# Five engines' orders and the PSUM pairs made anew in the first part and the mixer of a hybrid decoder layer on eight cores

## The chip, the cores and the metric

The kernel runs on one Trainium2 chip (trn2) with the same program on all 8 cores. Each core computes one half of one of the four sequences. The metric is the device time of the slowest core in microseconds (us), lower is better.

The engines are named as the profile names them: PE is TensorE (its matmuls; PEld its weight loads), DVE is VectorE, ACT is ScalarE, POOL is GpSimd, SP is SyncE, which only issues transfers.

## The reference

One decoder layer over x of shape (4, 8192, 1024), in three sub-layers, each wrapped as x + RMSNorm(f(RMSNorm(x))):

```python
z = h @ w_in                        # 1: token mixer
q_a, k_a, v_a, q_h, f_h, i_h, g_h = split(z)
attn = sliding_window_sink_attention(q_a, k_a, v_a, sinks)   # window 128, 8 query heads on 2
rec = hgrn2_group(q_h, f_h, i_h, g_h, lower_bounds, norm_w)  # gated recurrence, 4 heads of 128x128 state
m = concatenate([attn, rec]) @ w_out
c = memory_cross_attention(h, mem_n, wq, wk, wv, wo)         # 2: 4 heads into 256 memory tokens
y = conv_ffn(h, w_up, conv_w, conv_b, w_down)                # 3: up to 2x2816, width-3 causal conv, GeGLU, down
```

The recurrence is S = S * f + k v with q read out against S, so a core that holds the second half of a sequence needs the state at its start.

## The kernel before

**Stages.** The first part goes over 15 pairs of 128-token blocks (pairs 0 to 14) ahead of the core's own tokens and builds only the recurrence's state: norm, the projections f and i, and an accumulation into PSUM bank 7. Beside it the cross-attention weights are folded with the memory tokens (fk, fwk into wK; fv, fvw into wV) and the mixer's weights are loaded in fp32 and cast. The mixer goes over pairs 15 to 31: all six projections, attention, recurrence, and for each of its 33 blocks (31 to 63) the output projection wo, the folded cross-attention cs and vw, with two post norms. The feed-forward part (FFN) runs over 8 groups of 512 tokens: 22 steps up, then 4 down; from its second group on its order comes from formulas that the change doesn't touch.

**Steps.** Each engine goes through its own list of steps in a fixed order and waits at each step for semaphores that others raise. A step is named kind.pair or kind.block. Where a step waits, all that stands behind it in its engine's list waits too. The orders are written out by hand as text tables, one for each engine (`ORDER`, read in `build_program`); behind a PE step stands the first PSUM bank of the pair of banks that it writes (`s.31.0:6` takes banks 6 and 7). `before` is made from the same table: a PE step waits until the last reader of its banks is done.

The steps that the prediction speaks of:

- PE: n0t (16 transposes of two normed blocks, L671), mmt (the memory's, L683), f, qh, qa (32 matmuls of 256 columns, L697), i, g (16 of 512, L726), kv (L708, L711), ktt (transposes of kt, L676), sacc (state, L735), a (scores of the recurrence, L751), u (L744), o (its output, L760/L761), s (attention scores, 2 matmuls, L772/L773), pv (L785/L786), wo, cs, vw (16 of 512, L804), fk and fv (L811), fwk (L818), fvw (L826), n2t, uph, up (L842), dn (L853).
- ACT: n0q (square sums of x, L898), n0e (evicts n0t to hT, L907), kte (ktok, L912), th/tq/tg (tanh, L922, L967, L971), ln (L929 in the first part, L938 in the mixer), pw, en, ep (exp, L944, L952, L955), ie (L1000), ex (attention exp, L1017), pq0/pq1 (square sums after wo and vw, L1023), n1q (L1030), ce (cross-attention exp, L1035), fvwe (L1046). Tanh and ln are in different table sets, so going from one to the other issues ACT_TABLE_LOAD (L865).
- DVE: n0h (L1123), sc (casts the staged weights, L1156), fg (L1163), scan (the cumulative sum of log f, L1170/L1172), sub, kt (L1194), qt, am, tn, rec, pm0/padd0 and pm1/padd1 (post norm and residual, L1290, L1296), n1h, mxx, crc, cp.
- POOL: the small pow steps of all norms (L1389, L1392), the attention masks pm (L1487/L1489), frl (four loads of folded weights with cast, L1495), wc (33 casts of FFN weights from HBM to HBM, L1499/L1502).
- SP: xl and xm (load x blocks), stl (staged weights), ml (memory), n0x, kx, mx, n1x, cx (DMA transposes of normed x, kt, mix and the two hc tiles), xs, upl (FFN up weights; upl.0 waits for all of wc and for the last projections), n2l.

A chain of pair s in the first part: f, th, fg, ln, scan, pw, kt, ktt, kte, sacc. A chain of block b in the mixer: wo, pq0, the norm on POOL, pm0, padd0, n1q, n1h, n1x, cs, mxx, ce, cp, cx, vw. tT and hc are double buffered, so wo of block b+2 waits for vw of block b.

Of the kernel before, what the change touches and what calls it, by code (L numbers as in the profile page):

```python
# [85 lines left out]
f.13:4 fvw.2:0 fvw.3:2 fvw.4:4 fvw.5:0 fvw.6:2 f.14:4 ktt.12:6 i.13:0 sacc.12 ktt.13:6 i.14:2 sacc.13 fvw.7:0
qh.15:4 f.15:2 ktt.14:6 g.15:0 sacc.14 i.15:2 qa.15:0 kv.15:2 s.31.0:0 a.15:2 qh.16:4 s.31.1:6 f.16:0 u.15:2
qa.16:4 kv.16:0 o.15:2 g.16:4 i.16:0 pv.31.0:6 pv.31.1 s.32.0:0 s.32.1:2 qh.17:0 pv.32.0:2 pv.32.1 f.17:4
wo.31:2 a.16:4 s.33.0:6 u.16:0 s.33.1:4 qa.17:6 o.16:2 g.17:4 i.17:0 cs.31:6 kv.17:0 pv.33.0:2 pv.33.1 s.34.0:0
wo.32:4 s.34.1:6 qh.18:0 vw.31:2 u.17:4 a.17:6 pv.34.0:0 pv.34.1 f.18:6 s.35.0:2 wo.33:6 cs.32:0 o.17:2 s.35.1:4  # L90
# [35 lines left out]
kte.7 n0q.20 th.8 n0q.21 th.9 ln.8 ie.8 ln.9 n0q.22 pw.8 n0q.23 n0e.10 pw.9 kte.8 ie.9 kte.9 n0q.24 th.10 n0q.25
th.11 ln.10 ie.10 ln.11 pw.10 n0q.26 n0q.27 kte.10 fve.0 pw.11 ie.11 th.12 kte.11 ie.12 fve.1 n0q.28 n0q.29
fvwe.0 fvwe.1 th.13 fvwe.2 ln.12 ln.13 n0q.30 fvwe.3 pw.12 fvwe.4 n0q.31 pw.13 fvwe.5 fvwe.6 kte.12 th.14 ie.13
kte.13 ln.14 n0q.32 ie.14 n0q.33 pw.14 tq.15 fvwe.7 th.15 kte.14 tg.15 ln.15 ie.15 n0q.34 en.15 w.15 qae.15
ep.15 sb.30 ke.15 n0q.35 ex.31.0 tq.16 ex.31.1 th.16 n0q.36 sb.31 qae.16 n0q.37 osq.15 ke.16 tg.16 ln.16 ie.16  # L130
ex.32.0 ex.32.1 n0q.38 n0q.39 tq.17 en.16 w.16 ep.16 sb.32 th.17 pq0.31 ex.33.0 ex.33.1 sb.33 n1q.31 osq.16
qae.17 tg.17 ln.17 ie.17 ke.17 ce.31 en.17 w.17 ex.34.0 n0q.40 pq0.32 ep.17 sb.34 ex.34.1 tq.18 n0q.41 pq1.31
n1q.32 sb.35 th.18 ex.35.0 pq0.33 osq.17 ce.32 n1q.33 ex.35.1 tg.18 ln.18 ie.18 qae.18 pq1.32 en.18 w.18 ce.33
pq0.34 ep.18 sb.36 ke.18 tq.19 n1q.34 ex.36.0 ex.36.1 th.19 n0q.42 n0q.43 pq1.33 sb.37 ce.34 pq0.35 osq.18 tg.19
ln.19 n1q.35 ie.19 pq1.34 ex.37.0 ex.37.1 en.19 qae.19 w.19 ep.19 ke.19 sb.38 n0q.44 ce.35 pq0.36 n0q.45 ex.38.0
ex.38.1 n1q.36 sb.39 tq.20 th.20 pq1.35 ce.36 pq0.37 osq.19 tg.20 ln.20 n1q.37 ie.20 pq1.36 ex.39.0 ex.39.1
en.20 qae.20 w.20 ep.20 sb.40 ke.20 ce.37 pq0.38 n0q.46 n0q.47 ex.40.0 n1q.38 sb.41 pq1.37 ex.40.1 tq.21 pq0.39
osq.20 ce.38 n1q.39 th.21 tg.21 ie.21 ln.21 pq1.38 ce.39 pq0.40 en.21 w.21 ex.41.0 ex.41.1 qae.21 ep.21 n1q.40
sb.42 ke.21 tq.22 n0q.48 pq1.39 n0q.49 ce.40 pq0.41 sb.43 ex.42.0 ex.42.1 th.22 n1q.41 osq.21 tg.22 ln.22 pq1.40
ce.41 en.22 w.22 ie.22 pq0.42 ep.22 sb.44 ex.43.0 ex.43.1 qae.22 ke.22 n1q.42 sb.45 pq1.41 ex.44.0 ex.44.1  # L140
n0q.50 n0q.51 tq.23 ce.42 pq0.43 osq.22 th.23 n1q.43 tg.23 ln.23 pq1.42 ie.23 en.23 w.23 pq0.44 ep.23 sb.46
ex.45.0 ex.45.1 ce.43 n1q.44 qae.23 sb.47 ke.23 ex.46.0 ex.46.1 n0q.52 n0q.53 tq.24 pq1.43 ce.44 th.24 pq0.45
osq.23 pq1.44 n1q.45 tg.24 ln.24 ie.24 ex.47.0 ex.47.1 qae.24 en.24 pq0.46 w.24 ep.24 sb.48 ke.24 ce.45 n1q.46
tq.25 ex.48.0 sb.49 n0q.54 ex.48.1 n0q.55 pq1.45 ce.46 th.25 pq0.47 osq.24 tg.25 ln.25 n1q.47 pq1.46 ie.25
ex.49.0 ex.49.1 qae.25 en.25 w.25 ep.25 ce.47 pq0.48 sb.50 ke.25 ex.50.0 ex.50.1 n1q.48 sb.51 n0q.56 tq.26
# [1525 lines left out]
```

How the kernel before makes its waits and increments, by code:

```python
    def tensor_engine(pe):  # L657
        mm = pe.matmul
        for key in st.order["pe"]:
            kind, s = key[0], key[1]
            for reader in before.get(key, ()):
                pe.wait_ge(*at(*reader))
            u = U(key) if key in bank and kind not in ONE else None
            if kind == "n0t":
                pe.wait_ge(*at("n0h", 2 * s))
                pe.wait_ge(*at("n0h", 2 * s + 1))
                pe.wait_ge(*at("cdve", 0))
                ub = UB(key).rearrange("p (b k t) -> p b k t", b=2, k=8)
                for b in range(2):
                    for k in range(8):
                        ins = pe.transpose(ub[:, b, k, :], h0[b][:, k * 128:(k + 1) * 128], ident)
            elif kind == "ktt":
                pe.wait_ge(*at("kt", s))
                ub = UB(key)
                for i in range(8):
                    ins = pe.transpose(ub[:, i * 128:(i + 1) * 128], kt[:, i * 128:(i + 1) * 128], ident)
            elif kind == "mmt":
                pe.wait_ge(*at("mh", 1))
                pe.wait_ge(*at("cdve", 0))
                ub = UB(key).rearrange("p (b k t) -> p b k t", b=2, k=8)
                for b in range(2):
                    for k in range(8):
                        ins = pe.transpose(ub[:, b, k, :], mh[b][:, k * 128:(k + 1) * 128], ident)
            elif kind in ("f", "qh", "qa"):
                if s < PX:
                    pe.wait_ge(*at("n0e", s))
                else:
                    pe.wait_ge(*hx(2 * s))
```

## Time and profile before

| what | us |
|---|---|
| median of 3 runs | 2038.37 |
| runs | 2034.93 to 2320.04 |
| the profiled execution's own time | 2041.78 |
| its span, slowest core (core 1) | 2040.2 |
| spans of the 8 cores | 2017.0 to 2040.2 |
| granted clock of the 8 cores, share of full | 0.972 to 0.979 |

The profiled execution lies 3.4 us above the median; 1.6 us of its time lie outside the span. Times in a trace count from the span's start, on core 1.

### The profile page before, as it was taken

The numbers are of one execution on the slowest core, as the hardware profiler recorded it, in microseconds if no ns is written. First come the engines' busy times: TensorE is split into PE (matmuls) and PEld (weight loads), VectorE is DVE, ScalarE is ACT, GpSimd is POOL, SyncE is SP. The second block draws the span as 40 slices with busy tenths as digits, with TensorE's granted clock in tenths as the row PEclk, the third lists the DMA queues.
The fourth block names the chain that finished last, engine by engine and source line by source line (L and its number), as shares of the span: only waits on it lengthen the run. The fifth ranks groups of instructions, "written<-read, shape, count | busy, mean of one in ns | idle before, by whom it ended". The sixth has DMA issues, their size and how long they took to land.

```text
span 2040.2 us, 37438 instructions; the slowest of 8 cores (2017.0 to 2040.2 us)
## 1 busy us (share of the span) xinstructions
PE 1882.2 (92%) x11364; PEld 1005.4 (49%) x11364; DVE 1468.2 (72%) x2265; ACT 1123.1 (55%) x1910; POOL 553.7 (27%) x1285
## 2 busy tenths in 40 slices
...
GB/s 251 186 125 177 227 134 120 135 130 144 141 133 131 140 129 125 141 114 105 78 186 176 228 63 83 63 83 43 103 12 104 32 104 42 73 73 53 93 1 62
DMA packets 246292, 231.73 MB, mean 114 GB/s; under 512 B 201792, under 2 KB 202048, under 8 KB 245568
## 3 DMA queue, kind: packets, MB, share of 16 engines
...
q8 instruction: 96, 1.57, 0.3%
...
## 4 chain that ended last, share of the span: by engine, by line
PE 76%; DMA 7%; issue 5%; DVE 4%; ACT 4%; POOL 2%; SPq 1%; DVEq 0%; ACTq 0%; POOLq 0%
PE ps L842 29%; PE ps L853 15%; PE ps L804 12%; PE ps L697 9%; PE ps L726 6%; DMA tT_sb<-hc_sb 2%; DMA tT_sb<-mix_sb 2%; DMA fr_sb<-wfold 1%; DMA X_sb<-xall 1%; ACT L865 1%; ACT P_sb L1017 1%; DMA ktok_sb<-kt_sb 1%; POOL P_sb L1487 1%; POOL sm_sb L1389 1%; POOL sm_sb L1392 1%
## 5 line engine op out<-in xcount | busy, mean ns | idle before, releaser
L842 PE MATMUL ps<-h2T_sb,upw_sb 128*128 128x512 bf16 x2816 | 611.3, 379 | 3.0 <-DVE h2T_sb L1336 1.3
L842 PEld LDWEIGHTS ps<-h2T_sb,upw_sb 128*128 128x128 bf16 x2816 | 274.6, 98 | 332.7 <-issue 3.2
L853 PE MATMUL ps<-dnw_sb,aT_sb 128*128 128x512 bf16 x1408 | 305.2, 379 | 0.0
L1389 POOL TENSOR_SCALAR sm_sb<-sm_sb 128x1 f32<-128x1 f32 x230 | 72.7, 316 | 849.5 <-ACT junk_sb L1091 272.8
L1071 ACT ACTIVATE cb_sb<-ps,vecs_sb 128x512 f32<-128x512 f32 x352 | 254.5, 774 | 31.1 <-PE ps L842 29.4
L1344 DVE SCALAR_TENSOR_TENSOR cb_sb<-ps,vecs_sb,cb_sb 128x511 f32<-128x511 f32 x352 | 246.9, 742 | 21.3 <-ACT uh_sb L1078 10.0
L1354 DVE SCALAR_TENSOR_TENSOR cb_sb<-ps,vecs_sb,cb_sb 128x510 f32<-128x510 f32 x352 | 245.6, 738 | 0.0
L853 PEld LDWEIGHTS ps<-dnw_sb,aT_sb 128*128 128x128 bf16 x1408 | 137.8, 98 | 166.1
L1392 POOL TENSOR_TENSOR sm_sb<-sm_sb 128x1 f32<-128x1 f32 x230 | 152.4, 663 | 35.1 <-POOL sm_sb L1389 8.0
L1084 ACT ACTIVATE cb_sb<-cb_sb 128x512 f32<-128x512 f32 x176 | 110.8, 630 | 71.3 <-DVE cb_sb L1354 70.8
L1091 ACT ACTIVATE junk_sb<-ps 128x1024 bf16<-128x1024 f32 x32 | 32.7, 1023 | 200.3 <-PE ps L853 200.2
L1379 DVE SCALAR_TENSOR_TENSOR ftmp_sb<-ps,sm_sb,wbf_sb 128x1024 f32<-128x1024 f32 x32 | 41.1, 1284 | 138.9 <-POOL sm_sb L1392 138.8
L804 PE MATMUL ps<-wO_sb,tT_sb 128*128 128x512 bf16 x528 | 125.3, 392 | 16.3 <-DMA tT_sb<-mix_sb 15.2
L1290 DVE SCALAR_TENSOR_TENSOR tmp_sb<-ps,sm_sb,wb_sb 128x1024 f32<-128x1024 f32 x66 | 84.5, 1281 | 77.3 <-POOL sm_sb L1392 77.1
L804 PE MATMUL ps<-wV_sb,tT_sb 128*128 128x512 bf16 x528 | 128.4, 399 | 11.5 <-DMA tT_sb<-hc_sb 8.6
L1517 POOL TENSOR_TENSOR hal_sb<-uh_sb,vecs_sb 128x4 f32<-128x4 f32 x176 | 43.5, 251 | 327.1 <-ACT uh_sb L1078 284.8
L804 PE MATMUL ps<-wK_sb,tT_sb 128*128 128x512 bf16 x528 | 122.5, 386 | 10.1 <-DMA tT_sb<-hc_sb 10.1
L1372 DVE TENSOR_TENSOR aT_sb<-cb_sb 128x512 bf16<-128x512 f32 x176 | 119.8, 681 | 8.3 <-ACT cb_sb L1084 8.3
L697 PE MATMUL ps<-hT_sb,wA_sb 128*128 128x256 bf16 x1024 | 120.1, 277 | 5.5 <-ACT hT_sb L907 2.3
L726 PE MATMUL ps<-wA_sb,hT_sb 128*128 128x512 bf16 x512 | 121.2, 392 | 0.4 <-DVE mix_sb L1257 0.4
L1078 ACT ACTIVATE uh_sb<-ps 128x4 f32<-128x4 f32 x176 | 30.3, 172 | 150.9 <-PE ps L842 150.2
L697 PEld LDWEIGHTS ps<-hT_sb,wA_sb 128*128 128x128 bf16 x1024 | 100.0, 99 | 23.1 <-issue 10.4
...
## 6 DMA issues: line engine op xcount, KB each, us to landing
X_sb<-xall SPq DMA_DIRECT2D x97, 512.0 KB, 5.1
x2d<-X_sb SPq DMA_DIRECT2D x33, 512.0 KB, 3.6
xn_sb<-x2d SPq DMA_DIRECT2D x33, 512.0 KB, 4.8
xr_sb<-x2d SPq DMA_DIRECT2D x32, 512.0 KB, 3.8
out<-xr_sb SPq DMA_DIRECT2D x32, 512.0 KB, 2.6
stg_sb<-wst SPq DMA_DIRECT2D x24, 512.0 KB, 9.3
upb<-wup POOLq DMA_DIRECT2D x22, 512.0 KB, 6.4
upw_sb<-upb SPq DMA_DIRECT2D x22, 512.0 KB, 5.4
```

The costliest lines, as they stand in the source:

```text
L697: ins = mm(u[:, c * 256:(c + 1) * 256], w_[:, k, c0 + c * 128:c0 + (c + 1) * 128], hT[s % 2][:, k, :], start=k == 0, stop=k == 7)
L726: ins = mm(u[:, b * 512:(b + 1) * 512], hT[s % 2][:, k, b * 128:(b + 1) * 128], w_[:, k, 512:1024], start=k == 0, stop=k == 7)
L804: ins = mm(u[:, n * 512:(n + 1) * 512], tT[s % 2][:, k, :], w_[:, k, n * 512:(n + 1) * 512], start=k == 0, stop=k == 7)
L842: ins = mm(u[:, 512 * v:512 * v + 512], upw[:, j, v * 1024 + k * 128:v * 1024 + (k + 1) * 128], h2T[:, k, :], start=k == 0, stop=k == 7)
L853: ins = mm(u[:, n * 512:(n + 1) * 512], aT[:, j, i * 128:(i + 1) * 128], dnw[:, j, n * 512:(n + 1) * 512], start=j == 0, stop=j == NJ - 1)
L1071: ins = A(out=cb[n % 3][:, v, :], in_=U(("up", s, j))[:, v * 512:(v + 1) * 512], func=AF.Identity, bias=vecs[:, V_CB + 2 * j + v:V_CB + 2 ...
L1084: ins = A(out=cb[n % 3][:, 0, :], in_=cb[n % 3][:, 0, :], func=AF.Gelu_apprx_tanh)
L1344: ins = dve.scalar_tensor_tensor(cb[n % 3][:, v, 1:512], U(("up", s, j))[:, v * 512:v * 512 + 511], vecs[:, V_CW + 44 + 2 * j + v:V_CW + 4 ...
L1354: ins = dve.scalar_tensor_tensor(cb[n % 3][:, v, 2:512], U(("up", s, j))[:, v * 512:v * 512 + 510], vecs[:, V_CW + 2 * j + v:V_CW + 1 + 2 ...
L1372: ins = dve.tensor_tensor(aT[:, j, :], cb[n % 3][:, 0, :], cb[n % 3][:, 1, :], ALU.mult)
L1389: return pool.tensor_scalar(out_, in_, scale, eps, ALU.mult, ALU.add)
L1392: return pool.tensor_tensor(out_, in_, nhalf[:, 0:in_.shape[1]], ALU.pow)
```

## The change

Only the text of the five tables changes. Every step of a table is still there, once (525 PE, 680 ACT, 834 DVE, 661 POOL and 352 SP steps); their order within each engine and the PSUM banks behind PE steps are new. No instruction, shape, buffer or wait rule changes, though waits that follow from an order (the last reader of a bank, the last use of hT or tmp, the ACT table loads) follow the new one. The core of the diff:

```diff
     "pe": """
-n0t.0:0 n0t.1:0 f.0:0 f.1:2 i.0:0 n0t.2:2 ktt.0:6 i.1:0 sacc.0 n0t.3:2 ktt.1:6 f.2:4 f.3:0 sacc.1 i.2:2 mmt.0:0
-n0t.4:4 fk.0:0 ktt.2:6 i.3:2 sacc.2 n0t.5:0 ktt.3:6 f.4:2 sacc.3 f.5:0 i.4:2 n0t.6:0 fk.1:4 ktt.4:6 i.5:2 sacc.4
-n0t.7:0 ktt.5:6 f.6:2 sacc.5 f.7:0 i.6:2 n0t.8:0 fwk.0:4 fwk.1:2 fwk.2:4 ktt.6:6 i.7:0 sacc.6 n0t.9:2 ktt.7:6
+mmt.0:0 n0t.0:2 n0t.1:4 f.0:0 f.1:2 i.0:4 n0t.2:0 fk.0:2 ktt.0:6 f.2:0 sacc.0 i.1:4 n0t.3:2 ktt.1:6 fk.1:0 f.3:4
+sacc.1 i.2:2 n0t.4:0 ktt.2:6 f.4:4 sacc.2 i.3:2 n0t.5:0 fwk.0:4 fwk.1:2 ktt.3:6 f.5:0 sacc.3 i.4:4 n0t.6:2 fwk.2:0
...
     "act": """
-cact.0 cact.1 cact.2 n0q.0 cact.3 n0q.1 n0e.0 n0q.2 n0q.3 n0e.1 n0q.4 n0q.5 th.0 th.1 ln.0 ie.0 ln.1 n0q.6 pw.0
-n0q.7 n0e.2 kte.0 pw.1 mq.0 mq.1 n0e.3 ie.1 kte.1 th.2 n0q.8 th.3 n0q.9 ln.2 ie.2 ln.3 n0q.10 pw.2 n0q.11 n0e.4
-pw.3 kte.2 fke.0 ie.3 n0e.5 kte.3 n0q.12 th.4 n0q.13 th.5 ln.4 ie.4 ln.5 n0q.14 pw.4 n0q.15 n0e.6 kte.4 pw.5
+cact.0 cact.1 cact.2 cact.3 n0q.0 mq.0 mq.1 n0q.1 n0e.0 n0q.2 n0q.3 n0e.1 n0q.4 n0q.5 th.0 th.1 ln.0 ln.1 n0e.2 pw.0
+n0q.6 ie.0 n0q.7 pw.1 fke.0 kte.0 th.2 ie.1 kte.1 n0e.3 n0q.8 n0q.9 fke.1 ln.2 th.3 pw.2 ie.2 n0e.4 n0q.10 kte.2
+n0q.11 ln.3 th.4 pw.3 ie.3 n0e.5 n0q.12 kte.3 ln.4 n0q.13 th.5 pw.4 ie.4 ln.5 n0q.14 n0e.6 kte.4 pw.5 n0q.15 th.6
...
     "sp": """
-xl.0 xl.1 stl.0 stl.1 stl.2 stl.3 xl.2 xl.3 stl.4 stl.5 stl.6 stl.7 xl.4 xl.5 xl.6 xl.7 ml.0 ml.1 xl.8 stl.8
+xl.0 stl.0 ml.0 ml.1 stl.1 xl.1 stl.2 stl.3 xl.2 xl.3 xl.4 xl.5 stl.4 stl.5 xl.6 stl.6 xl.7 stl.7 xl.8 xl.9 stl.8
...
-n1x.59 xs.58 xm.61 cx.59 upl.0 n1x.60 kx.31 upl.1 mx.61 upl.2 xs.59 upl.3 xm.62 upl.4 cx.60 n2l.-1 n2l.0 upl.5
-n1x.61 upl.6 mx.62 upl.7 xs.60 n2l.1 upl.8 n2l.2 xm.63 upl.9 cx.61 n2l.3 upl.10 n1x.62 mx.63 xs.61 upl.11 cx.62
+n1x.57 xs.56 xm.59 kx.30 cx.57 n1x.58 mx.59 xs.57 cx.58 xm.60 mx.60 n1x.59 xs.58 xm.61 kx.31 cx.59 upl.0 upl.1
+n1x.60 upl.2 upl.3 upl.4 upl.5 mx.61 upl.6 upl.7 upl.8 upl.9 upl.10 xs.59 cx.60 n2l.-1 n2l.0 xm.62 n1x.61 n2l.1
...
```

In the first part the old ACT table has two tanh steps side by side and then two ln steps (th.4, th.5, ln.4, ln.5); the new one has them in turn for each pair (ln.3, th.4, ln.4, th.5). Counted by the rule in `scalar_engine`, the two tables issue 53 and 66 table loads beside the first one, 16 and 28 of them for th and ln of pairs 0 to 14. In the mixer the new ACT table mostly has ln right behind th (`th.18 ex.35.0 ln.18`), where the old one has some steps between.

## Rows read from the trace of the kernel before

**Rows 1.** The page: its head, and busy time of each engine
```profile
span 2040.2 us, 37438 instructions; the slowest of 8 cores (2017.0 to 2040.2 us)
...
PE 1882.2 (92%) x11364; PEld 1005.4 (49%) x11364; DVE 1468.2 (72%) x2265; ACT 1123.1 (55%) x1910; POOL 553.7 (27%) x1285
```

**Rows 2.** Windows by stage, core 1: busy us (instructions), clock, DMA share, GB/s
```profile
0.00:88.00 88.00, 53.72 (x441) 39.64 (x442) 41.86 (x59) 56.31 (x68) 22.88 (x46) 0.94 0.95 241
88.00:232.00 144.00, 125.29 (x967) 86.53 (x966) 84.13 (x106) 109.83 (x124) 34.24 (x54) 0.93 0.66 148
232.00:1102.00 870.00, 775.61 (x5497) 456.28 (x5494) 604.23 (x908) 495.67 (x867) 314.63 (x557) 0.96 0.66 136
1102.00:1193.00 91.00, 88.61 (x578) 42.84 (x579) 77.09 (x135) 51.86 (x109) 25.07 (x108) 1.00 0.51 165
1193.00:2040.00 847.00, 838.94 (x3887) 380.14 (x3885) 660.87 (x1061) 409.45 (x745) 156.90 (x522) 1.00 0.21 65
```

**Rows 3.** The chain that ended last: start us, us, what; three of its pieces
```profile
369.11 3.49 PE ps L697 x32
...
455.29 3.47 PE ps L804 x16
...
537.12 5.15 PE ps L804 x16
```

**Rows 4.** Timeline of PE in the first part: start, length, instruction, [idle before <- releaser]
```profile
28.53 8.67 PE L697 MATMUL ps<-hT_sb,wA_sb 128*128 128x256 bf16 x64 [2.33 <-ACT hT_sb L907]
...
55.28 7.15 PE L697 MATMUL ps<-hT_sb,wA_sb 128*128 128x256 bf16 x64
...
83.13 3.65 PE L697 MATMUL ps<-hT_sb,wA_sb 128*128 128x256 bf16 x32
...
227.06 3.66 PE L697 MATMUL ps<-hT_sb,wB_sb 128*128 128x256 bf16 x32
```

**Rows 5.** DMA issues of the first 60 us: count, KB each, median us to landing
```profile
DMA packets 4953, 15.55 MB, mean 259 GB/s; under 512 B 443, under 2 KB 699, under 8 KB 4948
...
X_sb<-xall SPq DMA_DIRECT2D x14, 512.0 KB, 16.9
...
fr_sb<-wfold POOLq DMA_DIRECT2D x1, 2048.0 KB, 34.6
```

**Rows 6.** Timeline of POOL: the first load of folded weights
```profile
22.44 1.16 POOL L1495 DMA_DIRECT2D fr_sb<-wfold  x1
```

**Rows 7.** A group of ACT in 88 to 232 us: busy, mean ns, idle before <- releaser
```profile
L865 ACT ACT_TABLE_LOAD x12 | 15.4, 1283 | 0.2
```

**Rows 8.** Waits of PE in 230 to 1102 us: total us, times, longest
```profile
PE ps L804 <- DMA tT_sb<-hc_sb: 18.7, 11, 4.3
PE ps L804 <- DMA tT_sb<-mix_sb: 15.2, 5, 7.9
```

**Rows 9.** Timeline of PE: cs and then vw of block 58
```profile
995.47 3.61 PE L804 MATMUL ps<-wK_sb,tT_sb 128*128 128x512 bf16 x16 [1.15 <-DMA tT_sb<-hc_sb]
...
1007.41 3.62 PE L804 MATMUL ps<-wV_sb,tT_sb 128*128 128x512 bf16 x16
```

**Rows 10.** Timeline of PE: wo and then cs of block 55
```profile
908.16 3.62 PE L804 MATMUL ps<-wO_sb,tT_sb 128*128 128x512 bf16 x16
...
924.62 3.62 PE L804 MATMUL ps<-wK_sb,tT_sb 128*128 128x512 bf16 x16
```

**Rows 11.** Groups of PE, DVE and ACT in 232 to 1102 us, columns as above
```profile
L1172 DVE TENSOR_TENSOR_SCAN Lt_sb<-rmask_sb,Lt_sb 128x1024 f32<-128x1024 bf16 x17 | 38.9, 2287 | 24.3 <-ACT Lt_sb L938 24.3
...
L772 PE MATMUL ps<-qa_sb,Kr_sb 64*128 64x512 bf16 x66 | 20.5, 384 | 27.7 <-ACT P_sb L1017 9.3 <-DVE tmp_sb L1290 6.1 <-DVE Am_sb L1217 4.6
...
L938 ACT ACTIVATE Lt_sb<-Ft_sb 128x1024 f32<-128x1024 f32 x17 | 18.0, 1057 | 0.2
```

**Rows 12.** Timeline of SP's DMA queue at the end of the mixer
```profile
1036.91 0.33 SPq L1603 DMA_DIRECT2D upw_sb<-upb  x1
1037.38 1.22 SPq L1567 DMA_TRANSPOSE tT_sb<-hc_sb  x1
```

More of the change, by code:

```diff
@@ L86 @@
[L86 to L90, printed above, removed]
@@ L120 @@
+uph.16:4 up.0.14:6 uph.17:4 uph.18:0 up.0.15:4 uph.19:0 uph.20:2 up.0.16:0 uph.21:2 up.0.17:6 up.0.18:2 up.0.19:4
+up.0.20:0 up.0.21:6
 """,
     "act": """
-cact.0 cact.1 cact.2 n0q.0 cact.3 n0q.1 n0e.0 n0q.2 n0q.3 n0e.1 n0q.4 n0q.5 th.0 th.1 ln.0 ie.0 ln.1 n0q.6 pw.0
-n0q.7 n0e.2 kte.0 pw.1 mq.0 mq.1 n0e.3 ie.1 kte.1 th.2 n0q.8 th.3 n0q.9 ln.2 ie.2 ln.3 n0q.10 pw.2 n0q.11 n0e.4
-pw.3 kte.2 fke.0 ie.3 n0e.5 kte.3 n0q.12 th.4 n0q.13 th.5 ln.4 ie.4 ln.5 n0q.14 pw.4 n0q.15 n0e.6 kte.4 pw.5
-fke.1 ie.5 n0e.7 kte.5 n0q.16 th.6 n0q.17 th.7 ln.6 ie.6 ln.7 n0q.18 pw.6 n0q.19 n0e.8 pw.7 kte.6 ie.7 n0e.9
@@ L126 @@
[L126 to L145, printed above, removed]
@@ new lines @@
+ie.5 n0e.7 n0q.16 kte.5 ln.6 n0q.17 th.7 pw.6 ie.6 n0e.8 n0q.18 n0q.19 ln.7 fve.0 kte.6 th.8 pw.7 fve.1 ln.8 ie.7
+n0e.9 pw.8 kte.7 n0q.20 n0q.21 th.9 fvwe.0 fvwe.1 ln.9 ie.8 n0e.10 n0q.22 n0q.23 fvwe.2 kte.8 fvwe.3 pw.9 th.10 ie.9
+fvwe.4 ln.10 n0q.24 kte.9 n0q.25 pw.10 fvwe.5 th.11 fvwe.6 ie.10 kte.10 fvwe.7 ln.11 n0q.26 n0q.27 ie.11 pw.11 th.12
+kte.11 n0q.28 ln.12 n0q.29 ie.12 pw.12 th.13 kte.12 ln.13 n0q.30 n0q.31 pw.13 ie.13 th.14 kte.13 n0q.32 ln.14 ie.14
+n0q.33 pw.14 n0q.34 tq.15 th.15 kte.14 n0q.35 ln.15 tg.15 ie.15 ke.15 en.15 w.15 ep.15 qae.15 sb.30 tq.16 n0q.36
@@ new lines @@
+ex.31.0 n0q.37 ex.31.1 th.16 ln.16 qae.16 sb.31 ke.16 osq.15 en.16 ie.16 tg.16 ex.32.0 ep.16 ex.32.1 n0q.38 tq.17
+n0q.39 th.17 w.16 sb.32 pq0.31 ex.33.0 ln.17 ex.33.1 n1q.31 ke.17 sb.33 qae.17 osq.16 en.17 w.17 ie.17 ep.17 sb.34
+tg.17 ce.31 tq.18 ex.34.0 ex.34.1 n0q.40 n0q.41 th.18 ex.35.0 ln.18 pq0.32 pq1.31 ex.35.1 n1q.32 sb.35 pq0.33 osq.17
+en.18 w.18 ep.18 tg.18 n1q.33 ie.18 sb.36 ce.32 qae.18 ke.18 n0q.42 ce.33 n0q.43 pq1.32 tq.19 pq0.34 ex.36.0 th.19
+ex.36.1 n1q.34 ln.19 pq1.33 ex.37.0 sb.37 pq0.35 osq.18 en.19 w.19 ep.19 tg.19 n1q.35 ce.34 ie.19 ex.37.1 sb.38
@@ new lines @@
+qae.19 ke.19 n0q.44 pq1.34 n0q.45 ce.35 pq0.36 sb.39 th.20 ex.38.0 n1q.36 ln.20 ex.38.1 tq.20 pq1.35 ex.39.0 en.20
+ep.20 ce.36 pq0.37 w.20 osq.19 sb.40 ie.20 n1q.37 ex.39.1 tg.20 qae.20 pq1.36 ce.37 ke.20 pq0.38 n0q.46 ex.40.0
+n0q.47 sb.41 n1q.38 pq1.37 ex.40.1 th.21 ln.21 tq.21 pq0.39 en.21 osq.20 n1q.39 ce.38 tg.21 w.21 ie.21 ex.41.0
+ex.41.1 ep.21 sb.42 pq1.38 ce.39 qae.21 pq0.40 ke.21 n1q.40 tq.22 n0q.48 n0q.49 pq1.39 ex.42.0 th.22 sb.43 ex.42.1
+ce.40 ln.22 pq0.41 osq.21 tg.22 n1q.41 pq1.40 en.22 ie.22 w.22 ex.43.0 ex.43.1 ep.22 qae.22 sb.44 ke.22 ce.41 pq0.42
```

326 lines of the change are left out of this document (165 added, 161 removed).

## The prediction

> **What bounds the kernel now.** The page comes first: PE is busy for 92% of the 2040.2 us span, far ahead of DVE [rows 1]. The windows by stage come next and say where the other 8% lies [rows 2]. From 1193 us to the end PE is busy for 838.94 of 847 us: there the FFN runs back to back, its order comes mostly from formulas, and nothing can be gained or lost. All that the change can move lies before. PE stands idle for 34.3 us of the first 88, 18.7 from 88 to 232 (rest of the first part), 94.4 from 232 to 1102 (the mixer) and 2.4 in the 91 us after it.
>
> Busy time hides some loss. In the chain of waits 32 matmuls of 256 columns take 3.49 us and 16 of 512 columns 3.47 us, but 16 of the same 512 columns take 5.15 us behind a wait [rows 3], so after pauses PE works slower for a while; the granted clock of these stages is 0.93 to 0.96 against 1.00 in the FFN [rows 2]. I counted the PE table with the full-speed durations of such rows: 155.1 us of work stand ahead of the mixer's first step (qh.15) and 738 us from there to the first up step. They took 227.1 us [rows 4] and, to 1102.6 us, 875.5. So 72 us are lost in the first part (28.5 of them before f.0 can start) and 137 in the mixer. The new tables hold the same PE work, so the question is how much of these 209 us of loss remains.
>
> **The start.** f.0 needs X0 to X3 normed and all of stl.0 to stl.7 cast. In SP's old order stl.7 is the 12th load; in the new one it is the 18th, since ml.0, ml.1 and xl.4 to xl.7 have gone ahead. The first 60 us move 15.55 MB at 259 GB/s [rows 5], 2 us for each load of 0.5 MB. f.0 began at 28.53 us [rows 4]; six loads more are about 12 us. Little of it stays, because the old PE stood idle behind f.1 anyway and came to f.2 only at 55.28 [rows 4]. In the new order f.2 stands behind fk.0, which needs the first folded weight. That load is issued behind the norm of X3, now the 10th load and not the 8th, 4 us later; it took 34.6 us in the crowd of loads [rows 5]. Old issue at 22.4 us [rows 6] plus 4 plus 34.6 is 61, or 52 if it takes 25.2, the median of all four such loads. Thus f.2 starts 2 to 12 us late. Against that mmt and both fk are then done, where the old order still waits for them. f.4, at 83.1 before [rows 4], has 1.7 us less work ahead of it (38.9 for 40.6). I take 4 us late at f.4, bounds 0 and 12.
>
> **The first part, and ACT in it.** From 88 to 232 us ACT is busy for 109.83 of 144 us [rows 2], with 12 table loads of 1283 ns [rows 7]. The new table has th and ln in turn for each pair, so between th.4 and tq.15 it issues 22: 10 x 1.283 = 12.8 us more. Six steps net that stood ahead of th.4 now stand behind it (n0e.5, ie.3, kte.3, pw.3, two n0q and fvwe.7, less fke.1): 7.4 us. So ACT has 130 us of work (109.8 + 12.8 + 7.4) for a stretch that took 144. If ACT idles for the same share as before, 76% busy, the stretch takes 170 us, 26 more; if it idles for only 10 us, it takes 140, 4 less. The new order has something that helps: PE work between f and ktt of a pair is 15.1 us in the mean where it was 12.9, for a chain whose shortest time in the trace is 13 us, and the fvw steps no longer stand right behind their load. The casts of stl.12 to stl.31 have also come ahead, onto a DVE busy for 84.13 of 144 us [rows 2]. With ACT as the fullest engine here, I take a busy share of 86%, 152 us: 8 us more. The mixer would start at 239 us.
>
> The Trainium skill (ScalarE: Activation LUTs, What ACT_TABLE_LOAD costs, and the rule in Table sets: the hidden batching unit to group calls by set) puts a switch at about 2.66 us, as a drain of 1.38 us follows the load, and speaks against this order. By that figure, an estimate, 10 more switches would be 26.6 us and the stretch at 86% busy 168 us, 16 more than I take: the second rival's side. In this trace a load's 1283 ns are all that separates the two steps around it [rows 7], so the sum stays with 12.8.
>
> **The mixer.** PE waits here for tT that DMA transposes bring, 33.9 us in 16 waits [rows 8], and at s (L772) for a free pair of banks or its operands, 27.7 us [rows 11]. I counted in both tables how much PE work stands between a step and the one that follows from it, against the shortest gap in the trace. From cs to vw that is 8.3 us: cs.58 ends 3.61 behind 995.47 and vw.58 starts at 1007.41 [rows 9]. From wo to cs it is 12.8 [rows 10]. Summed over the 33 blocks, the work falls short of 12.8 by 11.4 us in the old and 5.8 in the new table, short of 8.3 by 6.9 and 14.1. For the bank pairs of s it falls short of the last reader's shortest time by 15.2 and 5.3 us, for all banks by 28.4 and 21.6. Over all chains and banks it is 58 and 52 us, and with the median gap in place of the shortest 225 and 193. So the new table has 10 to 14% less of what makes PE wait; of 137 us that is 14 to 19.
>
> One thing goes the other way. Before, ln hardly ever waits in ACT's queue, 0.2 us in 17 steps, and scan waits 24.3 us on DVE for ln [rows 11]. With ln right behind th, ACT stands before ln while DVE does fg: counted as above, 29.7 us where it was 7.2. Behind it wait ex, ce, pq0 and pq1, which PE needs next. ACT is busy for 495.67 of 870 us [rows 2] and takes most of it; I put 5 us of it on the path. The mixer gives back 12 us. Bounds: 59 faster (all 27.7 us at s, half of the 33.9 at tT, and half of the 29 by which steps run slow behind pauses) and 20 slower (the whole of ACT's standing time lands on PE).
>
> **The end of the mixer.** SP issues upl.0 and at once n1x.60 behind it [rows 12]. In the new order two upl stand ahead of n1x.60, four more ahead of mx.61, five more ahead of cx.60. Each is 0.5 MB on the engines that also do the transposes, some 2 us by the rate of rows 5. mx.61 comes up to 8 us late where cs.60 and other work covers 3.5, cx.60 up to 10 where some 5 are covered. The loads have to be made some time, and the old order waits here too, so I take 3 us; bounds 0 and 12.
>
> **The sum.** 4 + 8 - 12 + 3 = 3 us over the profiled execution's 2041.8, 2044.8. The median of the runs is 3.4 us below that execution, so the forecast is 2041 us: no change that a measurement could tell.
>
> **The rivals.** *The mixer's waits go.* Longer distances for s to pv (10.5 to 14.8 us in the mean), kv to s (5.7 to 9.8) and pv to wo (15.0 to 19.0) mean that one late step no longer holds PE; then its clock stays up too, and the slow matmuls [rows 3] go with the waits. For it speaks that s loses most of its bank conflicts; against it that the loop wo, cs, vw, wo of the block after next has 44.8 us of PE work in both tables and needs 34.8 (3 x 3.47 + 12.8 + 8.3 + 3.3), so its slack is unchanged. It would give the 59 of the mixer's bound with the other terms as above: 2041.8 + 4 + 8 - 59 + 3 - 3.4 = 1994. It decides once about 53 us of the mixer's waits are gone.
>
> *ACT's order becomes the bound.* ACT stands before ln for its table and for fg, first in the first part (26 us, the share of 76% kept), then in the mixer (22 us more standing time, all on the path, nothing given back beyond the 14), with 4 at the start and 3 at the end: 2041.8 + 26 + 4 + 22 - 14 + 3 - 3.4 = 2079; without the gain of 14 it is 2093. It decides from the point where ACT's busy share in the first part can't pass 80%. For it speaks that n0e, ie and kte each fill a buffer that PE waits for; against it that ACT idles for 34 us of 144 now [rows 2], room for more than the 12.8.
>
> **How the numbers follow.** The forecast has 0.58, the first rival's side 0.22, the second's 0.20. 2%, about what a measurement of this kernel can tell from no change, is 41 us, and both rivals lie just past it (1994 and 2079), so these are also my chances for faster by over 2%, within 2% and slower by over 2%. The range goes past the one rival to 1990 and past the other to 2083; half of each rival's chance lies outside, about 2 in 10 together. All terms at their ends at once (0 to 12, -4 to 26, -59 to 20, 0 to 12) would reach from 1975 to 2108, but they don't fall together.
>
> **What would show it.** In the profile after: f.0 near 40 us and f.4 near 87; 66 table loads beside the first one, 28 of them before the mixer; the mixer's first step near 239 us, with ACT busy for 85% or more of the 150 us ahead of it; PE's waits at L772 halved, those of cs to vw not; ln with some 20 us of idle time in front of it on ACT and less at scan on DVE; the first up step near 1105 us. From there to the end nothing moves by more than 1 us. The prediction is wrong if the mixer takes under 835 or over 890 us, or if the first part ends before 228 or after 255.

## The result, and the profile after

The changed kernel takes 2052.16 us (median of 6 runs, 2048.37 to 2057.02), the kernel before 2035.58 in the same series; the ratio is 1.0069, 95% interval 1.0049 to 1.009. Ratios leave out the runs in which the cores of one die had a lower granted clock; that of the two medians here is 1.0081. The result is within 2% of before and inside the range, 11 us above the forecast of 2041; the change itself was forecast at 3 us slower and came out at 14 to 17. The profiled execution of before lies 6 us above its median and that of after on its own, so a difference of the two profiles comes out some 6 us smaller than one of the medians.

The page's head and its busy times, then the windows by stage of core 1 (after each stage's length: busy us and instructions of PE, PEld, DVE, ACT and POOL, then clock, DMA share, GB/s):

```profile
span 2050.7 us, 37451 instructions; the slowest of 8 cores (2027.2 to 2050.7 us)
...
PE 1879.8 (92%) x11364; PEld 1001.7 (49%) x11364; DVE 1468.4 (72%) x2265; ACT 1142.4 (56%) x1923; POOL 537.2 (26%) x1285
```

```profile
0.00:88.00 88.00, 47.18 (x368) 35.15 (x368) 34.33 (x50) 45.72 (x56) 19.41 (x40) 0.84 0.75 204
88.00:232.00 144.00, 119.49 (x968) 83.65 (x968) 91.91 (x119) 127.64 (x139) 32.22 (x56) 0.96 0.79 197
232.00:1102.00 870.00, 776.65 (x5530) 456.44 (x5531) 600.82 (x901) 502.46 (x865) 307.02 (x560) 0.95 0.62 131
1102.00:1193.00 91.00, 89.92 (x585) 43.30 (x584) 74.55 (x128) 53.82 (x114) 14.73 (x69) 1.00 0.55 174
1193.00:2040.00 847.00, 844.18 (x3906) 382.26 (x3905) 664.25 (x1069) 411.66 (x750) 163.09 (x558) 1.00 0.21 65
```

Against [rows 1, 2] PE does less in the first 232 us (166.67 us for 179.01), the same in the mixer, and ACT is now busy for 127.64 of the 144 us behind 88 where it was 109.83. The busy times of the mixer don't say where time went. Steps do. I counted off the matmuls of each table's steps in the traces of all 8 cores (on two cores of each trace some 175 of 11364 matmul records are missing; there a step is found by the sequence of lines around it). The figures are start times in us, means over the cores of the profiled execution; "at equal work" corrects for PE work that stands ahead of the step in one table and behind it in the other (5.3 us less at f.20, 0 at the others):

```
step               before    after   difference   at equal work
f.2                  54.9     64.9     +10.0
f.4                  82.7     88.6      +5.9
qh.15 (mixer)       225.2    234.3      +9.1        +9.1
wo.31               285.9    288.4      +2.5        +2.5
f.20                425.5    435.2      +9.7       +15.0
wo.60              1011.9   1012.5      +0.6        +0.6
up.0.21            1182.6   1187.9      +5.3        +5.3
first down step    1185.9   1194.3      +8.4        +8.4
span               2030.1   2039.0      +8.9        +8.9
```

Read from top to bottom: the first part costs 9.1 us, 6.6 of them are given back before wo.31, then 12.5 are lost between wo.31 and f.20, the mixer gives back 14.4 from there to wo.60, 4.7 are lost at its end (wo.60 to up.0.21) and 3.1 in front of the first down step. The loss in the middle is one wait. PE's waits from 230 to 1102 us on core 1 (total us, times, longest):

```profile
PE ps L798 <- DMA tT_sb<-hc_sb: 38.8, 15, 15.9
PE ps L738 <- DMA ktok_sb<-kt_sb: 5.7, 2, 3.1
...
PE ps L766 <- ACT P_sb L1011: 2.7, 2, 1.5
```

Before, the longest wait for hc's transpose was 4.3 us [rows 8]; now one takes 15.9. It is cs.31, and the chain of waits shows what it hangs on (start, us, what):

```profile
305.85 0.76 DVE hc_sb L1293
306.64 0.04 issue
306.69 0.04 issue
306.73 20.96 DMA tT_sb<-hc_sb
327.69 0.24 issue
327.93 4.96 PE ps L798 x16
```

The transpose n1x.31 is issued as soon as its input is there, and lands 21 us later. POOL's timeline and the DMA issues of 295 to 335 us (count, KB each, median us to landing) tell what lies beside it:

```profile
306.87 1.61 POOL L1493 DMA_DIRECT2D upb<-wup  x3
```

```profile
q0 software_dynamic: 96, 1.57, 35.8%
...
upb<-wup POOLq DMA_DIRECT2D x3, 512.0 KB, 17.4
...
tT_sb<-hc_sb SPq DMA_TRANSPOSE x1, 21.0
ktok_sb<-kt_sb SPq DMA_TRANSPOSE x1, 19.6
```

Three of the 33 wc copies are issued together 0.14 us behind n1x.31. The old POOL table issued wc.0 alone, at 305.07 us, 3.1 us behind n1x.31, whose transpose had landed by then (3.1 us). The old table issues one copy every 19 us, the new one two or three every 50 us. I had not looked at the POOL table's copies when I predicted.

### The profile page after: what moved, and what is told of

Same layout as the page of the kernel before. It is cut to its first block, busy times and chain, and to the rows that moved or that the text cites. A ratio compares the mean times of both kernels' runs of the same rounds, so it can differ in the third digit from the quotient of the medians.

```text
span 2050.7 us, 37451 instructions; the slowest of 8 cores (2027.2 to 2050.7 us)
## 1 busy us (share of the span) xinstructions
PE 1879.8 (92%) x11364; PEld 1001.7 (49%) x11364; DVE 1468.4 (72%) x2265; ACT 1142.4 (56%) x1923; POOL 537.2 (26%) x1285
## 3 DMA queue, kind: packets, MB, share of 16 engines
q8 instruction: 96, 1.57, 0.3%
## 4 chain that ended last, share of the span: by engine, by line
PE 71%; DMA 9%; DVE 6%; ACT 5%; issue 5%; POOL 3%; SPq 1%; DVEq 0%; ACTq 0%; POOLq 0%
PE ps L836 30%; PE ps L847 15%; PE ps L798 12%; PE ps L691 7%; DMA tT_sb<-hc_sb 4%; PE ps L720 3%; DMA fr_sb<-wfold 3%; DMA hT_sb<-h_sb 1%; POOL sm_sb L1386 1%; ACT hc_sb L1029 1%; DMA X_sb<-xall 1%; DVE tmp_sb L1284 1%; POOL sm_sb L1383 1%; DMA ktok_sb<-kt_sb 1%; ACT h_sb L892 1%
## 5 line engine op out<-in xcount | busy, mean ns | idle before, releaser
L1383 POOL TENSOR_SCALAR sm_sb<-sm_sb 128x1 f32<-128x1 f32 x230 | 79.4, 345 | 851.7 <-ACT junk_sb L1085 276.7
L1338 DVE SCALAR_TENSOR_TENSOR cb_sb<-ps,vecs_sb,cb_sb 128x511 f32<-128x511 f32 x352 | 246.9, 742 | 19.5 <-ACT cb_sb L1065 10.3
L798 PE MATMUL ps<-wV_sb,tT_sb 128*128 128x512 bf16 x528 | 135.5, 416 | 19.6 <-DMA tT_sb<-hc_sb 16.7
```

The lines of the kernel that those rows point to most:

```text
L798: ins = mm(u[:, n * 512:(n + 1) * 512], tT[s % 2][:, k, :], w_[:, k, n * 512:(n + 1) * 512], start=k == 0, stop=k == 7)
L1338: ins = dve.scalar_tensor_tensor(cb[n % 3][:, v, 1:512], U(("up", s, j))[:, v * 512:v * 512 + 511], vecs[:, V_CW + 44 + 2 * j + v:V_CW + 4 ...
```

## The experiments

All kernels differ from before or after in the order tables alone, but for e8. A time is given as ratio to the kernel before, with its 95% interval; step times are means over 8 cores of the profiled execution, and between kernels whose tables agree up to a step they scatter by some us (qh.15 between 234.3 and 239.2 in six of them, f.20 at 426.0 in e5 and at 419.1 in e10).

### Four cuts and moves: where is it lost, and is it the copies?

**e1_oldfirst_newmix.** Steps that started before qh.15 in old order, the rest in new:

```diff
 # PE, at the seam
-qh.15:4 f.15:2 ktt.14:6 g.15:0 sacc.14 i.15:2
+qh.15:4 f.15:0 ktt.14:6 g.15:2 sacc.14 i.15:0
```

> Every table has the old order for each step that started before the mixer's first PE step (qh.15), the new order behind it. Theory 'the parts add': in the two profiles qh.15 began 9.1 us later in the mean over the cores, so this one is 9 us faster than the changed kernel (about 2043 us, a ratio of 1.003 to 1.004 to the kernel before), with qh.15 back near 226 us and the 16 us wait at cs.31 still there. Rival 'the first part's lateness is made up for later': within 3 us of the changed kernel (2049 to 2055 us).

Measured 1.0152 (1.0137 to 1.0167). The first part is as before (qh.15 at 224.1), but a seam wait of 20.8 us on core 1 at ktt.14 spoils the cut: the new DVE table has all sc casts ahead of kt.14, and their loads had not been issued. It settles nothing but cs.31, which waits 18.6 us on core 1 again. The cut is mended in e6.

**e2_newfirst_oldmix.** The reverse cut: new order up to qh.15, old behind.

```diff
 # PE, behind the cut
-i.15:0
+i.15:2
```

> The reverse cut: new order up to qh.15, old order behind it. Theory 'the parts add': 9 us slower than the kernel before (ratio 1.004 to 1.005, about 2045 us), no wait over 8 us in the mixer. Rival 'made up for later': the mixer of old order takes up the late start, ratio under 1.002.

Measured 1.0094 (1.0071 to 1.0118): slower than expected, and no less than the whole change. qh.15 is 9.4 us late, wo.31 9.9, the first down step 4.8, so the steps show only a third of the 15 us by which the runs' medians differ. Still, with the old order behind it the first part's lateness is whole at wo.31, where the new order has given 6.6 us of it back.

**e3_spread.** After, the copies singly and some 19 us apart, but for the first two, which stay side by side:

```diff
-wa.17 wc.0 wc.1 wc.2 ra.16 rb.16 pm.34.0 pm.34.1 n0a.40 n0a.41 n0b.40 n0b.41 pm.35.0 pa0.32
+wa.17 ra.16 rb.16 wc.0 wc.1 pm.34.0 pm.34.1 n0a.40 n0a.41 n0b.40 n0b.41 pm.35.0 wc.2 pa0.32
...
```

> The changed kernel with one thing undone: the 33 HBM-to-HBM copies of FFN weights (wc) that the new POOL table issues in bursts of two or three every 50 us stand singly, every 19 us, as in the old table. Theory 'bursts of copies hold up the DMA transposes': cs.31's wait of 16 us goes, the ktok transposes land after 4 us again and not 9, the kernel is 12 to 20 us faster than the changed one (2033 to 2040 us) and level with the kernel before. Rival 'cs.31 and u wait for their place in SP's order': the waits stay and the time is 2048 us or more.

Measured 1.0125 (1.0089 to 1.016): a miss in the time, not in the cause. n1x.31 lands after 4.3 us, as the first two copies are now issued 5 us behind it, and cs.31's wait is gone (0.0 us, median of the cores) and f.20 begins 10.7 us earlier than after. Then all is lost again, for some single copies now fall on other transposes. PE's waits for hc in this kernel, and the one at cs.44:

```profile
PE ps L793 <- DMA tT_sb<-hc_sb: 37.9, 14, 6.1
```

```profile
643.74 5.37 PE L793 MATMUL ps<-wK_sb,tT_sb 128*128 128x512 bf16 x16 [5.80 <-DMA tT_sb<-hc_sb]
```

On the 8 cores n1x.44 lands after 8.2 us (median) with a copy 0.8 us behind it, and after 3.1 in the changed kernel, where none lies near. The same holds for n1x.48 (8.2 for 3.2).

**e4_bunch_old.** Before, its copies in the new table's bursts:

```diff
-n1b.31 ra.16 rb.16 wc.0 cr.17 wa.17 pm.34.0 n0a.40 n0b.40 pa0.32 pb0.32 pm.34.1 wc.1 n0a.41
+n1b.31 wc.0 wc.1 wc.2 ra.16 rb.16 cr.17 wa.17 pm.34.0 n0a.40 n0b.40 pa0.32 pb0.32 pm.34.1 n0a.41
...
```

> The kernel before with one thing done: its 33 wc copies in the bursts of the new table, in front of the same POOL steps. Theory 'bursts hold up the transposes': 8 to 18 us slower than the kernel before (ratio 1.004 to 1.009), ktok transposes land after 8 us or more. Rival 'SP's order': ratio within 0.998 and 1.002.

Measured 1.0232 (1.021 to 1.0254), more than twice the cost expected. The ktok transposes were not what suffered (3.5 us median): n1x.31 lands after 14.3 us (median; 3.1 before), cx.34 after 11.9 (5.3), cx.38 after 11.5 (3.4), and PE waits for each. In the changed kernel most bursts fall on ktok transposes (8.6 us there for 4.0 before), for which PE has more work at hand. So neither bunching nor spreading is good or bad in itself; what counts is which transpose a copy falls on.

### The burst alone, the first part alone, and ACT's table loads

**e5_wc_early.** After, with three tokens moved:

```diff
-n0a.38 n0b.38 n0a.39 vone.0 n0b.39 pa0.31 pb0.31 pm.33.0 pm.33.1 n1a.31 cr.17 n1b.31 wa.17 wc.0 wc.1 wc.2 ra.16
+n0a.38 wc.0 wc.1 wc.2 n0b.38 n0a.39 vone.0 n0b.39 pa0.31 pb0.31 pm.33.0 pm.33.1 n1a.31 cr.17 n1b.31 wa.17 ra.16
```

> The changed kernel with only its first burst, wc.0 to wc.2, moved 17 us up in POOL's order (from 307 to 289 us, in front of n0b.38), so that it no longer falls on n1x.31; all other bursts stay. Theory 'one burst on one transpose that PE needs at once costs the 16 us at cs.31, the other bursts stand where ktok has slack': cs.31's wait goes, f.20 begins 12 to 16 us earlier, the kernel is 10 to 16 us faster than the changed one (2036 to 2042 us). Rival 'what is won at cs.31 is lost again further on, as with the single copies': f.20 early, but first down step and time within 4 us of the changed kernel.

Measured 0.9984 (0.9958 to 1.0009), where after had 1.0069: 0.0085 of 2038 us are 17 us, and it is level with before. From qh.15 to f.20, the same steps in both, it takes 186.8 us where after takes 200.9: 14.1 less, about the wait that has gone. PE's waits:

```profile
PE ps L793 <- DMA tT_sb<-hc_sb: 18.3, 15, 3.4
PE ps L793 <- DMA tT_sb<-mix_sb: 9.5, 3, 4.4
```

The hc waits are back at the sum of before [rows 8]. f.20 starts 9.2 us earlier than after and nothing of it is lost further on (first down step 9.7 earlier).

**e6_cut295 and e7_cut295_wc_early.** Old order up to 295 us, when both tables have done nearly the same steps, new behind; e7 also moves the burst:

```diff
 # e6, PE
 f.17:4 wo.31:2 a.16:4 s.33.0:6 u.16:0 s.33.1:4
-qa.17:6
+kv.17:6 qa.17:2
 # e7, POOL
-n0b.36 n0a.37 n0b.37 ra.15
+n0b.36 n0a.37 wc.0 wc.1 wc.2 n0b.37 ra.15
```

> Old order for each step that started before 295 us, new order behind, its bursts included; at this time the two tables have done nearly the same steps, so there is no seam with a stall of its own (the cut at qh.15 had one of 20 us at ktt.14). Theory 'the parts add': 9 us less than the changed kernel, about 2043 us, f.20 about 0 to 2 us behind that of the kernel before, cs.31 still waits 13 to 18 us. Rival 'the late first part costs nothing in the end': 2049 us or more.

> Both at once: old order up to 295 us and new behind it, wc.0 to wc.2 at 267 us. Theory 'parts add': about 2027 us (2052 - 9 - 16), faster than both kernels, ratio 0.993 to 0.998 to the kernel before, with the mixer's other waits as in the changed kernel. Rival: the new mixer has nothing to give without its burst, ratio 1.000 or more.

e6 measured 1.0079 (1.0048 to 1.011): the theory that the parts add falls. With the first part of before it is no faster than after, since at wo.31 both stand within 2.1 us of each other. e7 measured 1.0016 (0.9996 to 1.0036), not the gain expected. Its burst is issued at 268.36 us on core 1 and falls on n0x.36 and n0x.37, which land after 12.7 and 12.0 us (medians; 4.7 and 4.4 in e6). SP's timeline, first e6, then e7:

```profile
274.25 2.62 SPq L1542 DMA_TRANSPOSE hT_sb<-h_sb  x2
279.12 1.22 SPq L1552 DMA_TRANSPOSE tT_sb<-mix_sb  x1
```

```profile
275.53 12.11 SPq L1542 DMA_TRANSPOSE hT_sb<-h_sb  x2
287.79 1.22 SPq L1552 DMA_TRANSPOSE tT_sb<-mix_sb  x1
```

mx.31 itself lands after 3.1 us, but it stands behind the two in SP's list so it is issued 8.7 us late and wo.31 begins 6.3 us later than before (a wait of 5.9 on core 1). What the new mixer gives behind it, 9.8 us up to up.0.21, is spent on that and on the wait in front of the first down step. The next experiments keep the new first part.

**e8_noswitch_new.** After, with exp(0 x) for the forget gate's tanh in pairs 0 to 14, so that the state at the core's start is another:

```diff
-            if kind in ("th", "tq", "tg"):
+            if kind in ("th", "tq", "tg") and not (kind == "th" and s < NP):
...
-                ins = A(out=dst, in_=U(("f", s)), func=AF.Tanh, scale=0.5)
+                ins = A(out=dst, in_=U(("f", s)), func=AF.Exp if s < NP else AF.Tanh, scale=0.0 if s < NP else 0.5)
```

> The changed kernel with the tanh of the forget gate of pairs 0 to 14 replaced by exp(0 x), of the same table set as ln, so 28 table loads of 1.283 us (36 us of ACT's time) go from the first part; the recurrence's state at the core's start is thus not that of the reference. Theory 'ACT's table loads set the first part' (the second rival of the prediction, in the small): qh.15 begins 8 to 20 us earlier than in the changed kernel (215 to 227 in place of 235 us) and the time falls by as much. Rival 'the loads fall in ACT's idle time': qh.15 within 3 us of the changed kernel.

Measured 1.0063 (1.0042 to 1.0083), after 1.0069. ACT in the first 232 us, first after, then e8:

```profile
L859 ACT ACT_TABLE_LOAD x28 | 35.9, 1283 | 1.5 <-PEq L320 1.1
```

```profile
L854 ACT ACT_TABLE_LOAD x1 | 1.3, 1283 | 1.1 <-PEq L315 1.1
```

Nearly 35 us of ACT's work go and qh.15 comes 2.1 us earlier (232.2 for 234.3), less than the 4.9 by which kernels of one order scatter there. The table loads were not the bound, though ACT was 89% busy in the stretch; the order of its other steps is not tested by this.

### How much one copy costs, and a version that keeps the good half

**e9_one_copy.** As e5, but wc.0 stays beside n1x.31:

```diff
-n0a.38 wc.0 wc.1 wc.2 n0b.38 n0a.39 vone.0 n0b.39 pa0.31 pb0.31 pm.33.0 pm.33.1 n1a.31 cr.17 n1b.31 wa.17 ra.16
+n0a.38 wc.1 wc.2 n0b.38 n0a.39 vone.0 n0b.39 pa0.31 pb0.31 pm.33.0 pm.33.1 n1a.31 cr.17 n1b.31 wa.17 wc.0 ra.16
```

> The changed kernel with wc.1 and wc.2 moved to 289 us, while wc.0 alone stays beside n1x.31 at 307 us. Theory 'the transpose waits for the bytes of the copies beside it': one copy of 0.5 MB in place of three leaves about a third of the 16 us at cs.31, 4 to 7 us, and the time lies 6 to 10 us below the changed kernel's. Rival 'any copy from POOL's queue beside a transpose holds it up for a fixed time': cs.31 waits 12 us or more, as with three.

Measured 1.0015 (0.9996 to 1.0033). The three kernels in one table (medians of 8 cores):

```
copies beside n1x.31    n1x.31 lands after    cs.31 waits
0 (e5)                        4.5 us             0.0 us
1 (e9)                        8.5                3.5
3 (after)                    18.5               13.4
```

The landing grows by 4 to 5 us for each copy, so it is not a fixed delay; whether the bytes or the number of copies counts, these runs don't tell. The wait with one copy is a quarter of that with three since PE had some work in hand.

**e10_tail.** As e5, with one exchange of PSUM pairs, and SP's transposes ahead of the loads at the mixer's end:

```diff
-up.0.19:4 up.0.20:0 up.0.21:6
+up.0.19:0 up.0.20:4 up.0.21:6
...
-cx.59 upl.0 upl.1 n1x.60 upl.2 upl.3 upl.4 upl.5 mx.61 upl.6 upl.7 upl.8 upl.9 upl.10 xs.59 cx.60
+cx.59 n1x.60 upl.0 upl.1 mx.61 upl.2 upl.3 xs.59 upl.4 cx.60 upl.5
...
```

> As e5_wc_early (wc.0 to wc.2 at 289 us) and two edits at the end of the mixer: the PSUM pairs of up.0.19 and up.0.20 are exchanged (0 and 4 for 4 and 0), so that the first down step's pair was last used two steps earlier, and SP issues n1x.60, mx.61 and cx.60 ahead of most of the 0.5 MB upl loads. Theory: the 2.8 us wait of the first down step goes whole (up.0.21 to the first down step 3.5 us and not 5.8), vw.60 waits under 3 us, together 3 to 6 us less than e5_wc_early, 2037 to 2041 us and thus below the kernel before. Rival: loads issued later make uph or up wait, no gain on e5_wc_early.

Measured 0.9941 (0.9921 to 0.996), faster than both kernels (2027.5 us median). After waits at the first down step, e10 doesn't:

```profile
1205.18 7.10 PE L847 MATMUL ps<-dnw_sb,aT_sb 128*128 128x512 bf16 x26 [2.82 <-DVE cb_sb L1348]
```

```profile
1179.75 5.56 PE L831 MATMUL ps<-h2T_sb,upw_sb 128*128 128x512 bf16 x25
1185.15 11.17 PE L842 MATMUL ps<-dnw_sb,aT_sb 128*128 128x512 bf16 x51
```

From up.0.21 to the first down step it takes 3.4 us (3.3 before) for 6.4 in after and e5. The pair of the first down step follows a count in the program and is always 0; the change had put up.0.20 on that pair, so the down step waited for DVE's last reader of it. SP's new order shows less. mx.61 lands after 4.0 us and cx.60 after 3.3 (8.0 and 7.2 in e5, 3.1 and 5.5 before), so the loads had held them up; but from f.30 to up.0.0 it takes 138.8 us for 139.2 in e5, and vw.60 still waits 3.5 us (5.0 in e5, 0.7 before; medians of the six cores with all records). In the profiles e10 is 5 us faster than e9 and e5, 3 of them at the first down step; in the runs it is 15 us faster than e9, which ran beside it. Much of the gain has no place that I can name.

**e11_tail_frl.** As e10, with frl.1 earlier:

```diff
-frl.0 n0a.4 n0b.4 n0a.5 n0b.5 pcar.1 n0a.6 pcar.2 n0b.6 n0a.7 n0b.7 n0a.8 n0b.8 frl.1 n0a.9
+frl.0 n0a.4 n0b.4 n0a.5 n0b.5 frl.1 pcar.1 n0a.6 pcar.2 n0b.6 n0a.7 n0b.7 n0a.8 n0b.8 n0a.9
```

> As e10_tail, and frl.1 (the second 2 MB folded weight) moved up in POOL's order from behind n0b.8 (80 us) to behind n0b.5 (37 us). Theory: fwk.0's wait of 7 us at 105 us goes; f.4 to f.8 take 3 to 7 us less. Rival: it collides with the X and weight loads of the first 60 us, f.2 begins 5 to 15 us later and nothing is won.

Measured 0.9933 (0.9916 to 0.995), 2025.3 us. The wait of fwk.0 at 105 us is gone, f.8 begins at 138.7 for 144.4 and qh.15 at 231.2 for 236.2, with f.2 where it was. The intervals of e10 and e11 overlap, so at the end the difference isn't shown.

**e12_old_wc23.** Before, with one copy moved up by eight POOL steps:

```diff
-pa0.48 pb0.48 pm.50.0 pm.50.1 n1a.48 n1b.48 n0a.56 n0b.56 n0a.57 n0b.57 wc.23 pa1.47
+pa0.48 pb0.48 wc.23 pm.50.0 pm.50.1 n1a.48 n1b.48 n0a.56 n0b.56 n0a.57 n0b.57 pa1.47
```

> The kernel before with one copy, wc.23, moved up from 744 us to 736 us in POOL's order; there mx.49's transpose, issued beside it at 744 us, took 14.9 us to land and wo.49 waited 8 us. Theory 'a copy beside a transpose that PE needs holds PE up, in the old order too': wo.49's wait falls below 3 us and the kernel is 2 to 7 us faster than before. Rival 'mx.49 was held up by the x loads and stores around it': wait and time stay (ratio within 0.999 and 1.001).

Measured 1.0005 (0.9988 to 1.0023). PE's waits from 725 to 775 us, first before, then e12:

```profile
PE ps L804 <- DMA tT_sb<-mix_sb: 7.9, 1, 7.9
```

```profile
PE ps L792 <- DMA tT_sb<-hc_sb: 4.1, 1, 4.1
```

The move is larger than the 8 us expected: the copy, issued within 0.6 us of mx.49 before, is now 13 to 21 us ahead of it. mx.49 lands after 3.1 us for 9.0 and wo.49 waits no more (before, 7.9 us on core 1, but 2.0 in the median of the cores). But cx.47, some 7 us behind the copy, now lands after 6.7 for 3.1, and vw.47 waits 2.9 (0.0 before). So the cause holds in the old order too, and the time is as before: the wait has moved.

## Why the prediction was right, and where its steps failed

The class and the range hold, and the forecast of about no change was right for partly wrong reasons: an unseen loss of 13 us at one wait, an end that cost 8 us for 3, and a mixer that otherwise gave back more than forecast. That these nearly cancel is luck.

- **The start (+4, bounds 0 and 12).** f.2 10.0 us late (2 to 12 forecast) behind fk.0, f.4 5.9 late: right, 2 us small. f.0 was forecast near 40 us and its bulk comes at 39.09, behind a wait of 5.73 for wA.
- **The first part (+8).** The mixer starts 9.1 us late for 12 forecast, at 237.8 us on core 1 for 239. ACT was 89% busy and made 28 table loads before the mixer, as said. Behind f.4 only 3.2 us were added. The 8 were hung on ACT (130 us of work at 86% make 151, not 152), and e8 shows that all 28 loads together are worth 2 us, within the scatter. A wait at fwk.0, for a folded weight issued late, was in no sum:

```profile
PE ps L812 <- DMA fr_sb<-wfold: 7.2, 1, 7.2
```

  e11 puts it at about 5 us. The second rival, ACT as the bound, is not borne out: 9 us in the first part for its 30, and hardly any idle time before ln in the mixer. The Trainium skill (ScalarE: Activation LUTs, What ACT_TABLE_LOAD costs, and Table sets: the hidden batching unit) puts a switch at about 2.66 us and would have calls grouped by set. Here taking the loads out moved the mixer's start by 2.1 us only; a load takes 1.28 us, the step behind it starts straight after it (below, at 346.37), and no drain shows.
- **From qh.15 to wo.31.** 6.6 us came back here, under the new order alone; the sum had that only within the mixer's. The stretch on core 1 in before, after and e2 (columns as in the windows above):

```profile
227.06:288.55 61.49, 54.52 (x457) 40.02 (x456) 45.75 (x66) 41.75 (x54) 21.47 (x35) 0.94 0.75 203
```

```profile
237.80:291.60 53.80, 51.03 (x456) 38.50 (x457) 36.84 (x47) 41.14 (x52) 14.53 (x31) 1.00 0.47 126
```

```profile
229.40:291.50 62.10, 56.09 (x457) 41.11 (x458) 36.53 (x50) 41.49 (x53) 16.95 (x33) 0.92 0.43 111
```

  PE does the same work. In the new order it waits less (2.8 us idle for 7.0), and its matmuls take 3.5 us less at a granted clock of 1.00 for 0.94. Early sc casts are not the reason: they are done by 235 us in after and by 270 in before, but in e2 by 226, and e2 takes as long as before. It is the order behind qh.15; which part of it is not shown.
- **The mixer (-12).** Measured at equal work, from qh.15 to up.0.21: -3.8, and that includes 4.7 lost at the end, a term of its own. Without the burst (e5) it is -18.4, 6.3 of it ahead of wo.31 and 12.1 behind it (9.8 in e7). The counted distances gave 14 to 19, and the 5 us for ln didn't come. So the counting was right in kind and about right in size; the step that failed is that it took the DMA transposes' own times as unchanged. On core 1 the waits at s are halved (12.9 us for 27.7), those for mix almost gone (2.0 for 15.2), those for hc the same without the burst. The first rival, 59 us, stays far away, as the argument against it said. (Of its price, the 29 us of slow steps stand in no row; 775.61 us busy less the 738 counted are 38.)
- **ln behind th (5 us).** Wrong: ACT idles 2.1 us in front of 17 ln steps, not 20, while scan's wait did fall (6.6 for 24.3):

```profile
L932 ACT ACTIVATE Lt_sb<-Ft_sb 128x1024 f32<-128x1024 f32 x17 | 18.0, 1057 | 2.1 <-DVE Ft_sb L1157 2.0
...
L1166 DVE TENSOR_TENSOR_SCAN Lt_sb<-rmask_sb,Lt_sb 128x1024 f32<-128x1024 bf16 x17 | 38.9, 2286 | 6.6 <-ACT Lt_sb L932 6.5
```

  ACT's timeline at pair 18 shows why. fg takes DVE 1.72 us from 344.25; the ex step and the table load fill just that time:

```profile
343.12 1.02 ACT L916 ACTIVATE Ft_sb<-ps 128x1024 f32<-128x1024 f32 x1 [1.17 <-PE ps L691]
344.04 1.02 ACT L1011 ACTIVATE P_sb<-ps 128x1024 bf16<-128x1024 f32 x1
345.07 1.28 ACT L859 ACT_TABLE_LOAD   x1
346.37 1.06 ACT L932 ACTIVATE Lt_sb<-Ft_sb 128x1024 f32<-128x1024 f32 x1
```

- **The end (+3), and nothing behind the first up step.** Too small: 4.7 us from wo.60 to up.0.21, and 3.1 more from PSUM pair 0 at the first down step, behind the line from which nothing was to move (e10). SP's bursts of loads do hold up mx.61 and cx.60, as said, but undoing them moved nothing (e5 and e10 both take 174.4 us from wo.60 to up.0.21 on the six cores with all records, 175.8 in after, 170.8 before). PE waits as long there as before (19.4 us for 19.5), but it is busy for 156.5 us with the work that took 151.5, at a granted clock of 0.92 for 0.95. What brings that about stays open.
